# Attention on one core: who multiplies the softmax rows by their reciprocals

## The chip, the cores and the metric

The kernel runs on one core of a Trainium2 chip. The metric is the device time of one launch in microseconds (us), median of several runs; less is better. Engines are named as in the profile: PE (TensorE), DVE (VectorE), ACT (ScalarE), POOL (GpSimd) and SP (SyncE, which issues the DMAs). Each engine works through its own instructions strictly in the order in which they are written, and waits at an instruction whose semaphore has not yet reached the wanted count.

## The reference, cut to what matters

Two layers: a gated Conformer convolution module, then gated multi-head latent attention, for 512 prompt positions and 32 sample positions. The part that matters here, per head:

```python
s = (einsum('bthc,bsc->bhts', q_lat, c) + einsum('bthr,bsr->bhts', q_rope, kr)) * ATTN_SCALE
s = where(allowed, s, -inf)
p = softmax(s, axis=-1)
o = einsum('bhts,bsc->bthc', p, c)      # then up-projected, gated with silu(z), projected out
```

So every row of scores is exponentiated, and divided by its sum, before it meets the values.

## The kernel before, in words

Attention is cut into 36 items (`NITEM`), nine for each of four groups of four heads (`NG`, `NS`). An item s of 0 to 7 is two heads by 128 query rows by n keys, n being 128, 256, 384 or 512 (`P * (s % 4 + 1)`); item 8 of a group is the 32 sample rows of all four heads stacked in one tile, 288 keys. A loop over 38 steps runs the items as a pipeline on PE, DVE and ACT, each of which has its own written order. In step i

- PE does: `transposes(i-2)` (line 1765, the probabilities turned through the identity), the first projection task of the step (`gtask`), `scores(i)` (line 1744), `values(i-2)` (line 1785), the second projection task of the step;
- DVE does: `pt_evac(i-2)` (its half of the turned probabilities out of PSUM, line 1263), the evacuation of the first task if it is DVE's, `normalise(i-1)` (reciprocal, line 1271, and the multiplication of the probabilities in SBUF, line 1274), `maxima(i)` (lines 1247 and 1251), `gated(i-2)`, the evacuation of the second task if it is DVE's;
- ACT does: `pt_evac(i-2)` (line 872), the evacuations of **both** tasks of the step where they are ACT's (`gevac`, lines 839, 842, 846), `exps(i)` (line 862, with the row sums), and in some steps the rounding of a weight unit (`hi`, line 447).

The projection tasks of head group g+1 (queries, keys and values; `GTASKS`, `STEP_TASKS`) are dealt out among the steps of group g, one or two to a step. Which engine empties a task's PSUM bank is fixed in `group_task`: the non-rotary queries ("nope"), the first halves of keys and the odd value tiles go to ACT, the rest to DVE. By these tables the **second** task of a step is ACT's in steps 13, 16, 18, 25, 26, 28 and 30 of those from step 10 on; from step 32 on there are no tasks.

The semaphores around the change: `transposes(i)` waits for `prob_done`; `exps(i)` waits for the negated maxima (`max_done`) and for `transposes(i-2)`; `values(i)` waits for both halves of `pt_evac(i)` and for `exps(i+1)`. POOL forms the low halves of weight units (`lo`, line 453) when ACT's `hi` is done.

Of the kernel before, what the change touches and what calls it, by code (L numbers as in the profile page):

```python
# [31 lines left out]
ACT = mybir.ActivationFunctionType  # L32
AX_X = mybir.AxisListType.X

P = 128
# [14 lines left out]
SKEYS = KEYS - SEQ  # L50
# [80 lines left out]
NS = 9  # L131
NITEM = NG * NS
# [3 lines left out]
def item(i):  # L136

    g, s = divmod(i, NS)
    return g, LAST_ORDER[s] if g == NG - 1 else s
# [7 lines left out]
for i in range(STEPS):  # L147
    n = PROLOGUE + sum(map(len, STEP_TASKS))
    STEP_TASKS.append([t for t in range(n, n + (1 if i % 4 == 3 else 2)) if t < NG * NTASK])
ACT_PT = NITEM - 5  # L150

AHEAD = {0: (10,), 1: (11,), 6: (12,), 7: (13,), 9: (14,), 10: (15,), 11: (16, 17), 15: (18,), 16: (19,), 19: (20,), 20: (21,), 21: (22, 23),
         24: (24,), 25: (25,), 28: (26,), 29: (27,), 30: (28,), 31: (29,), 33: (30,), 34: (31,)}
# [27 lines left out]
def task_bank(n):  # L181

    return 4 + n % 4 if n < PROLOGUE else 6 + n % 2
# [47 lines left out]
def build(nc, x_t, state_t, ckv_t, ckr_t, w_in, w_ao, w_kv, w_bi, w_qb, w_kb, w_bo, vecs_d, cc_d, ss_d, krs_d,  # L231
          y_out, conv_out, c_out, kr_out):
    ctx = ExitStack()
    with ctx:
        def sem(name):
            return ctx.enter_context(nc.semaphore(name))

        def keep(name, shape, dt=F32, side="left"):
            return ctx.enter_context(nc.sbuf_tensor(name, shape, dt, side=side))

        def region(side, *specs):
# [21 lines left out]
        rowsum = keep("rowsum", [P, 2, 2])  # L263
        rinv = keep("rinv", [P, 2, 2])
# [66 lines left out]
        o_evac, osq_done, hsq_done, xn_hi = sem("o_evac"), sem("osq_done"), sem("hsq_done"), sem("xn_hi")  # L331
        p_evac, psq_done, c_hi_done, qn_hi_done = sem("p_evac"), sem("psq_done"), sem("c_hi_done"), sem("qn_hi_done")
        g_evac_act, exp_done, pt_evac_act = sem("g_evac_act"), sem("exp_done"), sem("pt_evac_act")
        oe_hi, oe_lo = sem("oe_hi"), sem("oe_lo")
        oo_hi, f_evac, fsq_done = sem("oo_hi"), sem("f_evac"), sem("fsq_done")

# [9 lines left out]
        g_evac_dve, rope_done, max_done, prob_done, pt_evac_dve, att_done = (  # L346
            sem("g_evac_dve"), sem("rope_done"), sem("max_done"), sem("prob_done"), sem("pt_evac_dve"), sem("att_done"))
# [14 lines left out]
        def blk(b):  # L362
            return slice(b * HB, (b + 1) * HB)
# [9 lines left out]
        def half_of(q, b):  # L373

            return ps[:, 2 * q + b, 512 - HB:512] if b == 0 else ps[:, 2 * q + b, 0:HB]
# [90 lines left out]
        def cols(w, c, n=P):  # L466
            return w[0][:, c:c + n], w[1][:, c:c + n]
# [77 lines left out]
        def _(act):  # L545
# [162 lines left out]
            for n in range(2 * KD):  # L708
                b, k = divmod(n, KD)
                act.wait_ge(ln_norm, n + 1)  # L710
                if n >= 2:
                    act.wait_ge(yz_full, n - 1)
                nc.scalar.activation(silu_out(n), y[:, k, blk(b)], ACT.Silu, bias=vecs[:, V_BLN + k:V_BLN + k + 1],
                                     scale=vecs[:, V_GLN + k:V_GLN + k + 1]).then_inc(ln_silu, 1)
# [96 lines left out]
            for p in range(ZTASK, len(TASKS3)):  # L811
                evac_p(p)
                i = p - ZTASK
# [14 lines left out]
            def gevac(n):  # L828

                g, i = divmod(n, NTASK)  # L830
                kind, m, half, eng = GTASKS[i]
                if eng != "act":
                    return
                bank = task_bank(n)
                act.wait_ge(g_done, n + 1)
                slot0 = GH * (g % 2) + 2 * m
                if kind == "nope":
                    for e in range(2):
                        last = nc.scalar.activation(qT[0:NOPE, slot0 + e, blk(half)], ps[64 * e:64 * e + 64, bank, 0:HB], ACT.Copy)
                elif kind == "k":  # L840
                    for e in range(2):
                        last = nc.scalar.activation(kT[0:NOPE, slot0 + e, 400 * half:400 * half + 400],
                                                    ps[64 * e:64 * e + 64, bank, 0:400], ACT.Copy)
                else:
                    rows = min(P, KEYS - P * m)
                    last = nc.scalar.activation(vt[0:rows, KT * (g % 2) + m, :], ps[0:rows, bank, 0:GH * VH], ACT.Copy)
                last.then_inc(g_evac_act, 1)
# [6 lines left out]
            def exps(i):  # L854

                s = item(i)[1]
                act.wait_ge(max_done, i + 1)
                if i >= 2:
                    act.wait_ge(pt_done, i - 1)
                n, heads = (P * (s % 4 + 1), 2) if s < 8 else (SKEYS, 1)  # L860
                for e in range(heads):
                    last = nc.scalar.activation(probs[:, i % 2, e, 0:n], ps[:, 2 * (i % 2) + e, 0:n], ACT.Exp,  # L862
                                                bias=negmax[:, i % 2, e:e + 1], scale=SCALE,
                                                accum_out=rowsum[:, i % 2, e:e + 1])
                last.then_inc(exp_done, 1)

            def pt_evac(i):

                s = item(i)[1]
                n = P * (s % 4 + 1) if s < 8 else 2 * P  # L870
                act.wait_ge(pt_done, i + 1)
                nc.scalar.activation(pT[:, 0, 0:n], ps[:, 4, 0:n], ACT.Copy).then_inc(pt_evac_act, 1)

            for i in range(STEPS):
                tasks = STEP_TASKS[i]
                if i >= 2 and i - 2 < ACT_PT:
                    pt_evac(i - 2)
                for n in tasks:
                    gevac(n)
                if i < NITEM:  # L880
                    exps(i)
                if i in O_EARLY_AT:
                    act.wait_ge(att_done, O_EARLY_DONE)
                    act.wait_ge(scores_done, 2 * O_EARLY_DONE)
                for k in O_EARLY_AT.get(i, ()):
                    nc.scalar.activation(o_hi[:, k, blk(0)], zs[:, k, blk(0)], ACT.Copy).then_inc(oe_hi, 1)
                for u in AHEAD.get(i, ()):
                    hi(act, U_G + u)
# [29 lines left out]
        def _(dve):  # L918
            self_count = [0]

            def link(ins):

                self_count[0] += 1
                ins.then_inc(dve_self, 1)
                return self_count[0]
# [80 lines left out]
            for j in range(KD):  # L1006
                last = j == KD - 1
# [246 lines left out]
            def pt_evac(i):  # L1254

                s = item(i)[1]
                dve.wait_ge(pt_done, i + 1)
                if i >= ACT_PT:
                    n = P * (s % 4 + 1) if s < 8 else 2 * P
# [7 lines left out]
            def normalise(i):  # L1267
                s = item(i)[1]
                n, heads = (P * (s % 4 + 1), 2) if s < 8 else (SKEYS, 1)
                dve.wait_ge(exp_done, i + 1)  # L1270
                at = link(nc.vector.reciprocal(rinv[:, i % 2, 0:heads], rowsum[:, i % 2, 0:heads]))
                dve.wait_ge(dve_self, at)
                for e in range(heads):
                    last = nc.vector.tensor_scalar(probs[:, i % 2, e, 0:n], probs[:, i % 2, e, 0:n],  # L1274
                                                   rinv[:, i % 2, e:e + 1], None, ALU.mult)
                last.then_inc(prob_done, 1)
# [244 lines left out]
        def _(pe):  # L1521
# [27 lines left out]
            for j in range(KD):  # L1549
                if j == 0:  # L1550
                    for b in range(NB):
                        for k in range(KD):
# [5 lines left out]
                            for t in range(2):  # L1558
                                last = mm3(half_of(t, b), cols(slot(k), P * t), act_hi[:, k, blk(b)],
                                           act_lo[:, k, blk(b)], k == 0, k == KD - 1)  # L1560
                                if b and k == KD - 1:
                                    last.then_inc(mt_done, 1)
                for i in range(2 if j == 0 else 0, 3):
# [9 lines left out]
                    for k in range(KD):  # L1573
# [3 lines left out]
                        for b in range(NB):  # L1577
                            last = mm3(half_of(t % 2, b), w, act_hi[:, k, blk(b)], act_lo[:, k, blk(b)],
                                       k == 0, k == KD - 1)
# [49 lines left out]
            for k in range(KD):  # L1629
                pe.wait_ge(yz_lo, k + 1)  # L1630
                for m in range(O_FIRST):
                    last = product(m, U_AO, m, 0, [k])
# [26 lines left out]
            for p, (kind, m, b) in enumerate(TASKS3):  # L1659
# [5 lines left out]
                if kind == "kv" and m == KL:  # L1665
                    for k in range(KD):
                        last = mm3(ps[0:2 * ROPE, p % 4, 0:HB], cols(slot(U_KV + k), LORA, 2 * ROPE),
                                   act_hi[:, k, blk(b)], act_lo[:, k, blk(b)], k == 0, k == KD - 1)
# [84 lines left out]

            def transposes(i):
                s = item(i)[1]
                pe.wait_ge(prob_done, i + 1)
                if i == 0:
                    wait_evacs(PROLOGUE)
                if i >= 1:
                    pe.wait_ge(pt_evac_act, min(i, ACT_PT))  # L1760
                    pe.wait_ge(pt_evac_dve, i)
                if s < 8:
                    for e in range(2):
                        for t in range(s % 4 + 1):
                            last = nc.tensor.transpose(ps[:, 4 + e, P * t:P * t + P], probs[:, i % 2, e, P * t:P * t + P], ident[:])  # L1765
                else:
                    for t in range(3):
                        n = min(P, SKEYS - P * t)
                        last = nc.tensor.transpose(ps[0:n, 4 + t // 2, P * (t % 2):P * (t % 2) + P],
                                                   probs[:, i % 2, 0, P * t:P * t + n], ident[:])  # L1770
                last.then_inc(pt_done, 1)

            def values(i):

                g, s = item(i)
                pe.wait_ge(pt_evac_act, min(i + 1, ACT_PT))
                pe.wait_ge(pt_evac_dve, i + 1)
# [78 lines left out]
            for k in range(O_EARLY, KD):  # L1856
                pe.wait_ge(oo_lo, k - O_EARLY + 1)
                for n in range(4):
                    last = fproduct(n, [k])
# [93 lines left out]
```

## Time and profile before

| | |
|---|---|
| median of 3 runs | 597.37 us (596.7 to 597.7) |
| profiled execution | 596.86 us, its span 595.1 us |
| granted TensorE clock, mean | 0.985 |
| attention's items in the span | about 371 to 535 us |
| items 9 to 35 | about 413 to 535 us |

Times in rows are us from the start of the span. In the timeline a row is: start, duration of the row's instructions together, engine, line, operation, output <- inputs, shape, count, and in brackets the idle time of the engine before it with what ended that idle time. What a matmul row gives as duration contains a modelled end, so PE rows overlap.

### The profile page before, as it was taken

To read this page: it belongs to the slowest core of one execution; us is meant where nothing else is said; L and a number is where in the kernel's file an instruction comes from. 1 tells how busy PE (TensorE), PEld (TensorE's weight loads), DVE (VectorE), ACT (ScalarE), POOL (GpSimd) and SP (SyncE) were. 2 spreads that over 40 slices of the span, in tenths; PEclk is the share of its full clock that TensorE was granted. 3 is DMA by queue.
4 is the path that set the end of the run, shared out by engine and by line. 5 is a ranking of instruction groups with operands and counts; after the bars stand their busy time and mean duration, and the time that the engine had idled before them with its cause. 6 is when DMAs were issued, how large, how long until landed. Compare 5 with 4: busy or idle time off the path is not lost.

```text
span 595.1 us, 10872 instructions
## 1 busy us (share of the span) xinstructions
PE 539.4 (91%) x4060; PEld 492.9 (83%) x4060; DVE 425.3 (71%) x837; ACT 304.4 (51%) x732; POOL 303.6 (51%) x281
## 2 busy tenths in 40 slices
PE   0999999989897699989999998999999999899992
PEld 0899999989856699978999997787778778579992
DVE  4886999999998966797668112756777876883144
ACT  6754565385466883664336325345544455537220
POOL 4748978898899760673738731101301301426034
PEclk9999999999999799999999999899999999999997
DMA  7433133213305410341133322030030040111003
GB/s 253 116 86 104 43 107 93 85 44 108 91 1 132 132 52 1 104 128 34 36 107 109 104 79 69 3 89 19 2 90 20 0 125 20 54 54 55 1 30 122
DMA packets 31398, 43.17 MB, mean 73 GB/s; under 512 B 5841, under 2 KB 21745, under 8 KB 31345
## 3 DMA queue, kind: packets, MB, share of 16 engines
q1 hardware_dynamic: 31344, 42.47, 24.3%
q8 instruction: 32, 0.52, 0.4%
q14 instruction: 22, 0.17, 0.1%
HBM read 37.25 MB, written 3.10 MB: 68 GB/s over the span
## 4 chain that ended last, share of the span: by engine, by line
PE 56%; DVE 29%; ACT 5%; issue 4%; SPq 3%; DMA 2%; POOL 1%; DVEq 0%; POOLq 0%; ACTq 0%
PE ps L462 14%; PE ps L464 13%; PE ps L463 13%; DVE ps L1025 13%; PE ps L1744 4%; PE ps L1785 3%; PE ps L1765 2%; DVE ps L952 2%; DVE probs L1274 1%; ACT probs L862 1%; PE ps L1719 1%; DVE rowmax L1247 1%; SPq L518 1%; PE ps L1616 1%; DMA xT<-x_t 1%
## 5 line engine op out<-in xcount | busy, mean ns | idle before, releaser
L453 POOL TENSOR_TENSOR rlow_lo<-stage,rlow_hi 128x384 fp32r<-128x384 f32 (+2 forms) x88 | 98.1, 1128 | 197.7 <-ACT rlow_hi L447 197.7
L462 PE MATMUL ps<-act_hi,rlow_hi 128*128 128x272 f32 (+1 forms) x368 | 110.4, 300 | 13.9 <-issue 6.6
L1025 DVE SCALAR_TENSOR_TENSOR ps<-v,vecs,ps 128x574 f32<-128x574 f32 x162 | 118.4, 812 | 0.0
L462 PE MATMUL ps<-act_hi,rtop_hi 128*128 128x272 f32 x384 | 112.1, 292 | 3.8 <-DVE v L996 2.2
L464 PE MATMUL ps<-act_hi,rtop_lo 128*128 128x272 f32 x384 | 111.1, 289 | 0.0
L463 PE MATMUL ps<-act_lo,rtop_hi 128*128 128x272 f32 x384 | 110.5, 288 | 0.0
L464 PE MATMUL ps<-act_hi,rlow_lo 128*128 128x272 f32 (+1 forms) x368 | 107.7, 293 | 0.0
L463 PE MATMUL ps<-act_lo,rlow_hi 128*128 128x272 f32 (+1 forms) x368 | 107.6, 292 | 0.0
L462 PEld LDWEIGHTS ps<-act_hi,rlow_hi 128*128 128x128 f32 (+1 forms) x368 | 70.2, 191 | 16.7 <-issue 8.2
L453 POOL TENSOR_TENSOR rtop_lo<-stage,rtop_hi 128x384 fp32r<-128x384 f32 (+1 forms) x56 | 64.2, 1166 | 25.3 <-ACT rtop_hi L447 25.3
L462 PEld LDWEIGHTS ps<-act_hi,rtop_hi 128*128 128x128 f32 x384 | 72.3, 188 | 5.2 <-DVE v L996 2.7
L463 PEld LDWEIGHTS ps<-act_lo,rtop_hi 128*128 128x128 f32 x384 | 72.4, 188 | 0.1
L464 PEld LDWEIGHTS ps<-act_hi,rtop_lo 128*128 128x128 f32 x384 | 72.2, 188 | 0.0
L463 PEld LDWEIGHTS ps<-act_lo,rlow_hi 128*128 128x128 f32 (+1 forms) x368 | 70.4, 191 | 0.2
L464 PEld LDWEIGHTS ps<-act_hi,rlow_lo 128*128 128x128 f32 (+1 forms) x368 | 70.1, 191 | 0.0
L862 ACT ACTIVATE probs<-ps,negmax 128x128 f32<-128x128 f32 (+4 forms) x68 | 35.1, 522 | 44.8 <-DVE negmax L1251 44.4
L1380 POOL TENSOR_TENSOR part<-prod,part 128x574 f32<-128x574 f32 x41 | 53.9, 1316 | 2.6 <-ACT prod L602 1.2
L447 ACT ACTIVATE rlow_hi<-stage 128x384 fp32r<-128x384 f32 (+2 forms) x88 | 46.6, 551 | 9.0 <-DMA stage<-w_in 3.7
L602 ACT ACTIVATE prod<-v,vecs 128x574 f32<-128x574 f32 x57 | 42.1, 764 | 6.7 <-DVE v L996 4.4
L1744 PE MATMUL ps<-kT,qT 100*128 100x128 f32 (+3 forms) x128 | 41.0, 442 | 2.3 <-DMA qT<-rope_r 2.2
L447 ACT ACTIVATE rtop_hi<-stage 128x384 fp32r<-128x384 f32 (+1 forms) x56 | 30.5, 561 | 11.6 <-DVE stage L439 9.4
L1247 DVE TENSOR_REDUCE rowmax<-ps 128x1 f32<-128x128 f32 (+4 forms) x68 | 30.6, 480 | 7.0 <-PE ps L1744 6.7
(191 smaller groups left out, 1220.5 us busy)
## 6 DMA issues: line engine op xcount, KB each, us to landing
stage<-w_in SPq DMA_DIRECT2D x64, 192.0 KB, 2.7
stage<-w_bi SPq DMA_DIRECT2D x24, 256.0 KB, 2.7
stage<-w_ao SPq DMA_DIRECT2D x16, 256.0 KB, 3.0
stage<-w_bo SPq DMA_DIRECT2D x16, 256.0 KB, 2.8
stage<-w_qb SPq DMA_DIRECT2D x16, 192.0 KB, 2.6
xT<-x_t SPq DMA_DIRECT2D x4, 544.0 KB, 5.8
y_out<-xT SPq DMA_DIRECT2D x16, 136.0 KB, 1.8
stage<-w_kb SPq DMA_DIRECT2D x8, 256.0 KB, 2.6
```

Source lines behind the costliest of these rows:

```text
L447: nc.scalar.activation(slot(u)[0], stage[:, u % STAGES, 0:unit_cols(u)], ACT.Copy).then_inc(hi_done, 1)
L453: nc.gpsimd.tensor_tensor(l, stage[:, u % STAGES, 0:unit_cols(u)], h.bitcast(F32), ALU.subtract).then_inc(lo_done, 1)
L462: nc.tensor.matmul(out, wh, xh, start=start, stop=False)
L463: nc.tensor.matmul(out, wh, xl, start=False, stop=False)
L464: return nc.tensor.matmul(out, wl, xh, start=False, stop=stop)
L602: nc.scalar.activation(prod[:, i % PRODS, :], v[:, j % 2, w:w + CCOLS], ACT.Copy, scale=vecs[:, V_DW + WIDTH * j + w:V_DW + WIDTH * j + w ...
L862: last = nc.scalar.activation(probs[:, i % 2, e, 0:n], ps[:, 2 * (i % 2) + e, 0:n], ACT.Exp, bias=negmax[:, i % 2, e:e + 1], scale=SCALE, ...
L1025: ins = nc.vector.scalar_tensor_tensor(out=dst, in0=src, scalar=tap, in1=dst, op0=ALU.mult, op1=ALU.add)
L1247: at = link(nc.vector.reduce_max(rowmax[:, i % 2, e:e + 1], ps[:, 2 * (i % 2) + e, 0:n], axis=AX_X))
L1380: nc.gpsimd.tensor_tensor(p, prod[:, i % PRODS, :], prod[:, 0, :] if i == 1 else p, ALU.add).then_inc(padd_done, 1)
L1744: nc.tensor.matmul(ps[:, bank, 0:n], qT[0:QK, h, q:q + P], kT[0:QK, h, 0:n], start=True, stop=True).then_inc(scores_done, 1)
L1785: last = nc.tensor.matmul(ps[64 * e:64 * e + 64, out_bank(i), 0:P], vt[:, v0 + t, col:col + VH], pT[:, e, P * t:P * t + P], start=t == 0, ...
```

## The change

From item 9 on (`ACT_NORM = NS`, that is from the second head group) DVE only forms the reciprocals and signals `rinv_done`. The multiplication of the probabilities becomes one ACT instruction per head, a Copy with the reciprocal as per-row scale, in place. On ACT it stands in step i, after the evacuations of the step's tasks and ahead of `exps(i)`, and handles item i-1. PE's transposes wait for `prob_done_act` from item 9 on.

```diff
+ACT_NORM = NS
...
+            def normalise(i):
+
+                s = item(i)[1]
+                n, heads = (P * (s % 4 + 1), 2) if s < 8 else (SKEYS, 1)
+                act.wait_ge(rinv_done, i - ACT_NORM + 1)
+                for e in range(heads):
+                    last = nc.scalar.activation(probs[:, i % 2, e, 0:n], probs[:, i % 2, e, 0:n], ACT.Copy,
+                                                scale=rinv[:, i % 2, e:e + 1])
+                last.then_inc(prob_done_act, 1)
...
                 for n in tasks:
                     gevac(n)
+                if ACT_NORM < i <= NITEM:
+                    normalise(i - 1)
                 if i < NITEM:
                     exps(i)
...
                 dve.wait_ge(exp_done, i + 1)
+                if i >= ACT_NORM:
+                    nc.vector.reciprocal(rinv[:, i % 2, 0:heads], rowsum[:, i % 2, 0:heads]).then_inc(rinv_done, 1)
+                    return
...
-                pe.wait_ge(prob_done, i + 1)
+                pe.wait_ge(prob_done, min(i + 1, ACT_NORM))
+                if i >= ACT_NORM:
+                    pe.wait_ge(prob_done_act, i - ACT_NORM + 1)
```

ACT's queue in steps 16 and 17, before (`pT` is `pt_evac`, `vt` and `qT` are the two tasks' evacuations, `probs,rowsum` the exponentials):

```order
L872 ACTIVATE pT<-ps 128x256
L846 ACTIVATE vt<-ps 128x256
L839 ACTIVATE qT<-ps 64x272 x2
L862 ACTIVATE probs,rowsum<-ps,negmax 128x512 x2
L447 ACTIVATE rlow_hi<-stage 128x384
L872 ACTIVATE pT<-ps 128x384
```

The exponentials stand right behind the evacuation `qT` here. The same place of ACT's queue in the changed kernel, whose line numbers are a few higher:

```order
L884 ACTIVATE pT<-ps 128x256
L848 ACTIVATE vt<-ps 128x256
L841 ACTIVATE qT<-ps 64x272 x2
L875 ACTIVATE probs<-probs,rinv 128x384 x2
L864 ACTIVATE probs,rowsum<-ps,negmax 128x512 x2
L449 ACTIVATE rlow_hi<-stage 128x384
L884 ACTIVATE pT<-ps 128x384
```

The multiplication of item 15 stands behind the evacuation `qT` of the step's second task.

DVE's queue in step 16, before:

```order
L1263 COPY pT<-ps 128x256
L1271 RECIPROCAL rinv<-rowsum 128x2
L1274 TENSOR_SCALAR probs<-probs,rinv 128x384 x2
L1247 TENSOR_REDUCE rowmax<-ps 128x1 x2
L1251 TENSOR_SCALAR negmax<-rowmax 128x2
```

The multiplication of item 15 stands between the reciprocal and the row maxima of item 16. In the changed kernel DVE has at this place:

```order
L1277 COPY pT<-ps 128x256
L1286 RECIPROCAL rinv<-rowsum 128x2
L1261 TENSOR_REDUCE rowmax<-ps 128x1 x2
L1265 TENSOR_SCALAR negmax<-rowmax 128x2
```

The row maxima follow the reciprocal at once. PE's order is the same in both kernels.

## Rows read from the trace of the kernel before

**Rows 1.** The page's first part: busy us, share of span, instructions.
```profile
span 595.1 us, 10872 instructions
PE 539.4 (91%) x4060; PEld 492.9 (83%) x4060; DVE 425.3 (71%) x837; ACT 304.4 (51%) x732; POOL 303.6 (51%) x281
```
**Rows 2.** Windows: stretch, length, busy of PE, PEld, DVE, ACT, POOL, PEclk, DMA.
```profile
418.00:512.00 94.00, 91.04 (x719) 72.98 (x720) 70.95 (x197) 46.73 (x143) 16.50 (x14) 1.00 0.17 46
518.00:524.00 6.00, 4.11 (x45) 2.97 (x46) 5.23 (x12) 3.27 (x10) 3.07 (x3) 1.00 0.27 84
370.00:375.00 5.00, 3.58 (x18) 3.51 (x19) 1.41 (x5) 2.91 (x7) 1.05 (x2) 0.79 0.06 15
```
**Rows 3.** Waits, 418 to 535: who waited for whom, total us, times, longest.
```profile
PE ps L1785 <- ACT pT L872: 3.7, 5, 1.9
PE ps L1765 <- DVE probs L1274: 1.0, 2, 0.6
```
**Rows 4.** Timeline of PE: transposes that open steps 14, 17, 19, 26, 27, 29, 31.
```profile
435.11 1.09 PE L1765 MATMUL ps<-ident,probs 128*128 128x128 f32 x8 [0.33 <-DVE probs L1274]
448.66 0.82 PE L1765 MATMUL ps<-ident,probs 128*128 128x128 f32 x6
457.93 0.49 PE L1769 MATMUL ps<-ident,probs 128*128 128x128 f32 x3
489.79 0.82 PE L1765 MATMUL ps<-ident,probs 128*128 128x128 f32 x6
495.09 1.03 PE L1765 MATMUL ps<-ident,probs 128*128 128x128 f32 x8
502.70 0.38 PE L1765 MATMUL ps<-ident,probs 128*128 128x128 f32 x2
511.34 0.82 PE L1765 MATMUL ps<-ident,probs 128*128 128x128 f32 x6
```
**Rows 5.** Timeline of ACT: second-task evacuations of steps 13, 16, 18, 25, 26, 28, 30.
```profile
434.82 0.80 ACT L839 ACTIVATE qT<-ps 64x272 f32<-64x272 f32 x2 [3.60 <-PE ps L464]
448.86 0.80 ACT L839 ACTIVATE qT<-ps 64x272 f32<-64x272 f32 x2 [2.62 <-PE ps L464]
458.13 0.39 ACT L846 ACTIVATE vt<-ps 128x256 f32<-128x256 f32 x1 [2.88 <-PE ps L1721]
489.99 0.38 ACT L846 ACTIVATE vt<-ps 128x256 f32<-128x256 f32 x1 [1.59 <-PE ps L1721]
495.29 0.80 ACT L839 ACTIVATE qT<-ps 64x272 f32<-64x272 f32 x2 [2.01 <-PE ps L464]
502.89 0.38 ACT L846 ACTIVATE vt<-ps 128x256 f32<-128x256 f32 x1 [3.33 <-PE ps L1721]
511.54 0.38 ACT L846 ACTIVATE vt<-ps 128x256 f32<-128x256 f32 x1 [3.14 <-PE ps L1721]
```
**Rows 6.** Groups by form: ACT copies in SBUF with a per-row scale (busy, mean ns).
```profile
L662 ACT ACTIVATE kr<-mean_b,vecs 128x128 f32<-128x128 f32 x6 | 1.9, 389 | 0.0
L602 ACT ACTIVATE prod<-v,vecs 128x574 f32<-128x574 f32 x57 | 42.1, 764 | 6.7 <-DVE v L996 4.4 <-POOL part L1380 2.3
```
**Rows 7.** Timeline of PE and ACT: wait of `values(30)`, and the copy it waits for.
```profile
520.09 0.44 PE L1785 MATMUL ps<-pT,vt 128*64 128x128 f32 x4 [1.89 <-ACT pT L872]
...
519.45 0.59 ACT L872 ACTIVATE pT<-ps 128x512 f32<-128x512 f32 x1
```
**Rows 8.** Timeline of DVE: two multiplications of 512 keys; POOL beside the second.
```profile
434.17 0.88 DVE L1274 TENSOR_SCALAR probs<-probs,rinv 128x512 f32<-128x512 f32 x2
...
451.36 1.63 DVE L1274 TENSOR_SCALAR probs<-probs,rinv 128x512 f32<-128x512 f32 x2
...
451.61 1.09 POOL L453 TENSOR_TENSOR rlow_lo<-stage,rlow_hi 128x384 fp32r<-128x384 f32 x1 [4.83 <-ACT rlow_hi L447]
```
**Rows 9.** Groups by form, DVE, 418 to 535: the multiplications (busy us, mean ns).
```profile
L1274 DVE TENSOR_SCALAR probs<-probs,rinv 128x512 f32<-128x512 f32 x12 | 8.1, 716 | 0.2
L1274 DVE TENSOR_SCALAR probs<-probs,rinv 128x384 f32<-128x384 f32 x12 | 6.8, 609 | 0.2
L1274 DVE TENSOR_SCALAR probs<-probs,rinv 128x256 f32<-128x256 f32 x12 | 3.9, 370 | 0.2
L1274 DVE TENSOR_SCALAR probs<-probs,rinv 128x128 f32<-128x128 f32 x12 | 2.9, 283 | 0.2
L1274 DVE TENSOR_SCALAR probs<-probs,rinv 128x288 f32<-128x288 f32 x3 | 1.7, 553 | 0.1
```

More of the change, by code:

```diff
@@ L333, in build @@
         g_evac_act, exp_done, pt_evac_act = sem("g_evac_act"), sem("exp_done"), sem("pt_evac_act")
+        prob_done_act, rinv_done = sem("prob_done_act"), sem("rinv_done")
         oe_hi, oe_lo = sem("oe_hi"), sem("oe_lo")
```

## The prediction, made before the changed kernel ran

> **What bounds the kernel now.** I read the page first: PE is busy 91% of the 595.1 us span, DVE 71%, ACT 51% [rows 1]. Those are averages over stages, so I cut out the stretch in which the changed steps run. From 418 to 512 us PE is busy 91.0 of 94 us at a granted clock of 1.00, DVE 71.0 and ACT 46.7 [rows 2]: PE is the bound there, and what counts is every wait that PE itself gets. The waits view says how little PE waits now between 418 and 535 us: 3.7 us in five waits for ACT's copies of the turned probabilities, and 1.0 us in two waits for the multiplication that is moved [rows 3]. So DVE's multiplication, at 23.4 us of busy time for items 9 to 35 (sum of the five groups) [rows 9], is nearly all hidden behind PE, and its removal as such can give PE back hardly more than that 1.0 us, or 4.7 us if the waits for ACT went too.
>
> **What moves.** ACT gets the multiplication at a later point of the step than DVE had it. DVE multiplied item i-1 after the step's first task; ACT does so after the evacuations of both tasks. Where the second task is ACT's, ACT cannot begin before PE has finished that task, and the very next thing that PE has in its queue is the transposes of item i-1, which now wait for ACT. Before, PE ran from the task straight into the transposes: in six of the seven places the row of the transposes shows no wait, and they start even before the evacuation of the task does (448.66 against 448.86 in step 16, 495.09 against 495.29 in step 26) [rows 4, 5]. In the changed kernel PE must sit through evacuation plus multiplication. That happens in steps 13, 16, 18, 25, 26, 28 and 30.
>
> **What one multiplication costs on ACT.** The trace has the same form, a Copy in SBUF with a per-row scale: 128x128 takes 0.389 us, 128x574 takes 0.764 us, and six of the former fill 1.9 us, so the next begins about 0.09 before the last has ended [rows 6]. The slope is 0.375/446 = 0.00084 us a column, hence 0.39, 0.50, 0.52, 0.60 and 0.71 us for 128, 256, 288, 384 and 512 keys. An item of two heads takes twice that less 0.09: 0.69, 0.90, 1.12 and 1.33; the sample item, one instruction, 0.52. PE starts 0.05 after an ACT result (519.45 + 0.59 = 520.04, then 520.09) [rows 7].
>
> **The seven stalls.** Each is the end of the evacuation [rows 5] (for the single `vt` copies 0.09 earlier, by the overlap just read), plus the item's multiplication, plus 0.05, less the start of the transposes now [rows 4].
> Step 13, 512 keys: 435.62 + 1.33 + 0.05 = 437.00, less 435.11: 1.89.
> Step 16, 384 keys: 449.66 + 1.12 + 0.05 = 450.83, less 448.66: 2.17.
> Step 18, 288 keys: 458.43 + 0.52 + 0.05 = 459.00, less 457.93: 1.07.
> Step 25, 384 keys: 490.28 + 1.12 + 0.05 = 491.45, less 489.79: 1.66.
> Step 26, 512 keys: 496.09 + 1.33 + 0.05 = 497.47, less 495.09: 2.38.
> Step 28, 128 keys: 503.18 + 0.69 + 0.05 = 503.92, less 502.70: 1.22.
> Step 30, 384 keys: 511.83 + 1.12 + 0.05 = 513.00, less 511.34: 1.66.
> The sum is 12.05 us. The 0.33 that PE waits for DVE in step 13 is in its term already.
>
> **What hides elsewhere.** In the other steps from 10 on, the second task is DVE's or missing, so ACT has its multiplication done while PE is still in scores, values or that second task. I cost those at nothing. The cover is thinnest in steps 15, 17 and 22, where ACT's or DVE's evacuation of a longer first task comes late; I put 0 to 1 us on the three together.
>
> **Queued behind the moved instruction.** On ACT the exponentials of item i, the rounding of weights and the next copy `pT` follow it, and PE's values wait for that copy. Where PE is late by 1.7 to 2.2 us but ACT only by one multiplication (about 1.1), PE's old waits for that copy shrink, so a part of the stalls comes back. There are 3.7 us of such waits, 1.89 of them at 520.09 [rows 3, 7]. The bound from the one side is that none comes back, because ACT's copy moves as far as PE does; from the other that all 3.7 do. On DVE the maxima now follow the reciprocal at once, which lets exponentials start earlier where they are bound by DVE. I take 0.4 to 0.8 at each of the waits, about 2.1 in all, and 0.5 of it lost again in steps 15, 17 and 22: 1.6 back. The tail from step 32 on has no tasks, and there DVE's work before each exponential becomes shorter while ACT's becomes longer; I count it as even.
>
> **A rule that speaks for the change.** DVE's multiplication of 512 keys takes 0.88 us alone and 1.63 us when a POOL subtraction of weights runs beside it [rows 8]. The Trainium skill, "SBUF — State Buffer", section "Who interferes with whom", says that a VectorE instruction in a mode that uses two ports shares a port pair with GpSimd and that the later of the two is blocked for the whole instruction, and that ScalarE has ports of its own. The trace agrees. By this rule the move to ACT removes such blocking. What that is worth in time I read from the waits: the blocked items appear in PE's waits with no more than the 1.0 us above [rows 3], so it changes a rival's price, not the sum.
>
> **A rule that speaks against it.** Two heads of 512 keys cost 0.88 us on DVE undisturbed [rows 8] and 1.33 on ACT by the estimate above. The Trainium skill, "ScalarE: Activation LUTs", section "Rules for kernel authors", says to give multiplications to VectorE. If only that difference told, the seven steps would lose about 0.4 us each, 3 us in all; the order of the queue makes it 12.
>
> **The sum.** 12.05 - 1.6 = 10.45 us on the profiled execution's 596.86 us: 607.3. The median of the runs is 0.5 above the profiled one, so I say 607.8.
>
> **Rivals.**
> DVE is the hidden bound (faster). If the multiplication on ACT were done before PE reaches the transposes everywhere, PE's waits for DVE and for the copies behind ACT would go: 1.0 + 3.7 = 4.7 us, 592.7 us. It decides at one point: whether the multiplication starts before the second task has ended. For it: DVE's blocking by POOL, and 71 of 94 us busy. Against it: ACT's order, which the evacuation of the second task heads. 4%.
> Only the price of the instruction counts. PE's starts may lag its queue so that the evacuation hides behind something that I do not see; then 3 us, 600.4 us. Against it: PE's 91 of 94 us busy. 8%. Should PE's slack there swallow even that, the time stays within 0.2% of before, about what a measurement of this kernel can tell from no change; 2% of the 8 for that.
> TensorE's clock falls in the gaps. From 370 to 375 us, after PE had waited several us for its first scores, the granted clock is 0.79; from 518 to 524, with a wait of 1.89 us in it, it is 1.00 [rows 2, 7]. My gaps are of the second kind, 1 to 2.4 us, but there are seven. Were the clock 0.9 over the 80 us from step 13 on, PE's work would be 9 us longer: 616 us. 6%.
>
> **Range and chances.** The forecast has 82%. Its own bounds: nothing returned and 1 us more in the thin steps gives 596.86 + 13.05 = 609.9, and instructions 0.1 us longer each add 1.3 over the seven steps, 611.2; everything returned gives 605.2 + 0.5 less, with instructions 0.1 shorter, 603.9. I reach a little towards the second rival and take 602.5 to 611.5. Faster by over 0.2%: 0.04; within: 0.02; slower: 0.94.
>
> **What would show it.** Right: in the changed trace PE waits for ACT's multiplication ahead of the transposes in the seven steps named, 1 to 2.4 us each and 10 to 12 in all, and hardly in others; in step 16 the order on ACT reads evacuation, multiplication, exponentials without a gap, and PE idles beside the first two. ACT's busy time rises by about 6 x (0.69 + 0.90 + 1.12 + 1.33) + 3 x 0.52 = 26 us, DVE's falls by about 23, and no DVE row is stretched by POOL in the multiplications of items 9 on. PE's wait at 520.09 shrinks. Wrong: if PE's waits at those seven places stay under 0.5 us, the stall is not there; if the granted clock between 430 and 512 us falls under 1.00, the third rival has part of it; if ACT's instructions are far from 0.39 to 0.71 us, the term is mis-sized.

## The result, and the profile after

The changed kernel takes 611.84 us (median of 4 runs, 609.57 to 611.98) against 597.54 us before, ratio 1.0224 with a 95% interval of 1.0206 to 1.0241. A second set of runs gave 610.33 us and 1.0216 (1.0192 to 1.0240). It is slower, as forecast; the forecast of 607.8 us was too small by 2.5 to 4 us, and the first median lies 0.3 us above the upper end of the range. The profiled execution took 609.57 us, span 607.8: 12.7 us more span than before.

The page after, as in [rows 1]:

```profile
span 607.8 us, 10899 instructions
PE 541.8 (89%) x4060; PEld 494.8 (81%) x4060; DVE 404.7 (67%) x786; ACT 328.9 (54%) x783; POOL 302.6 (50%) x281
```

DVE is rid of 20.6 us of work and ACT has 24.5 us more, about what was said (23 and 26). From 418 to 512 us PE was busy 91.0 of 94 us before [rows 2]; now the same stretch reads:

```profile
418.00:512.00 94.00, 83.94 (x662) 67.61 (x662) 49.40 (x140) 57.42 (x158) 13.28 (x12) 0.98 0.13 41
```

PE lost 7 us of work in it and does the rest later. Where PE stands idle is seen in the seven transposes of [rows 4], in the same order:

```profile
435.96 1.06 PE L1784 MATMUL ps<-ident,probs 128*128 128x128 f32 x8 [2.15 <-issue]
451.67 1.47 PE L1784 MATMUL ps<-ident,probs 128*128 128x128 f32 x6 [1.94 <-issue]
463.23 0.52 PE L1788 MATMUL ps<-ident,probs 128*128 128x128 f32 x3 [0.94 <-issue]
496.68 0.85 PE L1784 MATMUL ps<-ident,probs 128*128 128x128 f32 x6 [1.52 <-issue]
504.33 1.06 PE L1784 MATMUL ps<-ident,probs 128*128 128x128 f32 x8 [2.16 <-issue]
513.20 0.66 PE L1784 MATMUL ps<-ident,probs 128*128 128x128 f32 x2 [1.10 <-issue]
525.13 0.85 PE L1784 MATMUL ps<-ident,probs 128*128 128x128 f32 x6 [1.52 <-issue]
```

Six of these had no idle time before. The profile names no releaser ("issue") here, but ACT's timeline in step 16 shows what PE waits for (columns as in [rows 5]):

```profile
449.77 0.79 ACT L841 ACTIVATE qT<-ps 64x272 f32<-64x272 f32 x2 [2.74 <-PE ps L466]
450.46 1.11 ACT L875 ACTIVATE probs<-probs,rinv 128x384 f32<-128x384 f32 x2
451.60 0.69 ACT L864 ACTIVATE probs<-ps,negmax 128x512 f32<-128x512 f32 x1
```

ACT sat idle for 2.74 us until PE had finished the second task, then evacuated it and multiplied until 451.57, and PE's transposes began at 451.67. The multiplication itself was not late for want of the reciprocal: it stood behind `qT`. At all seven places PE starts 0.10 us after the end of ACT's multiplication (worked out from the timelines), so what the profile leaves unnamed is this wait.

The instruction's price by form, 411 to 548 us (busy, mean ns, idle before):

```profile
L875 ACT ACTIVATE probs<-probs,rinv 128x512 f32<-128x512 f32 x12 | 8.0, 714 | 2.3 <-DVE rinv L1286 2.3
L875 ACT ACTIVATE probs<-probs,rinv 128x384 f32<-128x384 f32 x12 | 6.7, 606 | 1.7 <-DVE rinv L1286 1.7
L875 ACT ACTIVATE probs<-probs,rinv 128x256 f32<-128x256 f32 x12 | 5.4, 498 | 0.7 <-DVE rinv L1286 0.7
L875 ACT ACTIVATE probs<-probs,rinv 128x128 f32<-128x128 f32 x12 | 4.1, 392 | 0.9 <-DVE rinv L1286 0.9
```

These are 0.39, 0.50, 0.61 and 0.71 us, where 0.39, 0.50, 0.60 and 0.71 were worked out from [rows 6].

How the delay grows can be read by matching the starts of the same instruction in the two traces (after less before, us; worked out from the rows of the transposes and values of each item; a number alone is the item whose transposes start, "values 15" the start of that item's values):

```
item whose transposes start     9     11    12    14    15    values 15  17    23    24    25    27     values 27  29     35
after less before            -0.61 -0.97  0.86  0.93  3.01   4.19      5.30  5.19  6.89  9.24  10.50  12.11     13.79  12.70
```

The steps at the seven places are 1.83, 2.08, 1.11, 1.70, 2.35, 1.26 and 1.68: 12.01 us. Within items 15 and 27, between transposes and values, another 1.18 and 1.61 us appear, though PE waits for nobody there. About 1.5 us come back in the other stretches (0.36 up to item 11, 1.09 after item 29, 0.04 net between). In item 15 an old wait of PE for ACT's copy, 0.37 us at 451.97, is gone as well, so what comes back is nearer 1.9 us and the extra jump there nearer 1.55.

The -0.61 was there before the first changed step. It comes from the stretch from 370 to 375 us, which had a granted clock of 0.79 in the kernel before [rows 2] and has 1.00 in this execution, behind the same wait of PE for a DMA. The rows are of the kernel before, then of the changed one:

```profile
371.42 0.68 PE L1744 MATMUL ps<-kT,qT 100*128 100x128 f32 x4 [2.16 <-DMA qT<-rope_r]
371.61 0.68 PE L1761 MATMUL ps<-kT,qT 100*128 100x128 f32 x4 [2.17 <-DMA qT<-rope_r]
370.00:375.00 5.00, 3.39 (x22) 3.32 (x23) 1.93 (x6) 3.09 (x7) 1.04 (x2) 1.00 0.07 17
```

The two extra jumps are the clock. The stretch with item 15's transposes and the one with item 27's, columns as in [rows 2]:

```profile
449.00:455.00 6.00, 4.06 (x22) 3.87 (x21) 0.63 (x2) 4.03 (x10) 1.00 (x1) 0.73 0.09 35
...
509.00:521.00 12.00, 10.90 (x69) 8.61 (x69) 5.51 (x16) 6.38 (x19) 1.97 (x2) 0.86 0.08 24
```

The granted clock is 0.73 and 0.86 of full speed on average, so a part of either stretch ran at the lower of the two levels, 1.2 GHz, right behind idle times of 1.94 and 1.10 us; before, the whole of 418 to 512 us had 1.00. One can also see it in the rows: the six transposes at 451.67 take 1.47 us where the same six took 0.82 [rows 4].

### The profile page after: what moved, and what is told of

It reads as the page before. It is cut to its first block, busy times and chain, and to the rows that moved or that the text cites. A ratio compares the mean times of both kernels' runs of the same rounds, so it can differ in the third digit from the quotient of the medians.

```text
span 607.8 us, 10899 instructions
## 1 busy us (share of the span) xinstructions
PE 541.8 (89%) x4060; PEld 494.8 (81%) x4060; DVE 404.7 (67%) x786; ACT 328.9 (54%) x783; POOL 302.6 (50%) x281
## 4 chain that ended last, share of the span: by engine, by line
PE 59%; DVE 24%; issue 6%; ACT 5%; SPq 3%; POOL 2%; DMA 2%; POOLq 0%; DVEq 0%; ACTq 0%
PE ps L464 14%; PE ps L466 14%; PE ps L465 14%; DVE ps L1039 11%; PE ps L1761 4%; PE ps L1804 3%; PE ps L1784 3%; DVE ps L966 2%; POOL part L1397 1%; PE ps L1736 1%; SPq L520 1%; PE ps L1633 1%; ACT probs L864 1%; DVE y L949 1%; DMA xT<-x_t 1%
```

## The experiments

Each is the changed kernel with one edit. Experiments 1 to 4, 5 to 7 and 8 each have their own runs of the kernel before, and the ratio is to those. The kernel before itself varies with its mean granted clock, from about 597 us at 0.985 to 598.5 to 599 at 0.980 in experiments 1 to 7, so differences of a few tenths of a per cent have to be read beside the clock.

**1. ACT multiplies ahead of the second evacuation.** In the steps other than the seven nothing moves.

```diff
-                for n in tasks:
+                for n in tasks[:1]:
                     gevac(n)
                 if ACT_NORM < i <= NITEM:
                     normalise(i - 1)
+                for n in tasks[1:]:
+                    gevac(n)
```

> ACT keeps all 27 items' multiplications, but does each one before the evacuation of the step's second task instead of behind it; only steps 13, 16, 18, 25, 26, 28 and 30 differ from the changed kernel. Theory (the order of ACT's queue makes seven stalls of PE): the waits of PE ahead of the transposes in those steps go, 12 us and the clock's part with them, and the time is that of the kernel before less what the freed DVE gives back: 593.5 to 597.5 us. Rival (ACT is too slow for the work wherever it stands): stays above 603. Rival (the lower clock has a cause of its own): about 600, with the granted clock still low near 450 and 510 us.

Measured: 596.96 us against 598.03, ratio 0.9986 (0.9976 to 0.9996). The whole loss is gone with seven exchanges in ACT's queue, all multiplications still on ACT. That it is 0.14% faster than before is not shown to come from the change: its runs had a mean clock of 0.985 against 0.982, at the same clock both kernels take about 597 us, and between the transposes of items 9 and 35 the two profiled executions agree within 0.1 us. The same place as above:

```profile
446.07 1.13 ACT L875 ACTIVATE probs<-probs,rinv 128x384 f32<-128x384 f32 x2
448.93 0.80 ACT L841 ACTIVATE qT<-ps 64x272 f32<-64x272 f32 x2 [1.73 <-PE ps L466]
449.75 0.69 ACT L864 ACTIVATE probs<-ps,negmax 128x512 f32<-128x512 f32 x1
```

ACT multiplies in time in which it would be idle, and PE's transposes start at 448.73 without a wait, ahead of the evacuation:

```profile
448.73 0.82 PE L1786 MATMUL ps<-ident,probs 128*128 128x128 f32 x6
```

**2. The seven items back on DVE, the other twenty on ACT.** The semaphore counts, cut here, follow the list.

```diff
+ACT_ITEMS = [k for k in range(NS, NITEM) if k not in (12, 15, 17, 24, 25, 27, 29)]
...
-                if ACT_NORM < i <= NITEM:
+                if i - 1 in ACT_ITEMS:
                     normalise(i - 1)
```

> The changed kernel, but the seven items whose multiplication stood behind a second task of ACT (12, 15, 17, 24, 25, 27, 29) are multiplied on DVE as before; the other 20 from item 9 on stay on ACT. Theory: no stalls, 594 to 598 us; the other 20 multiplications cost nothing. Rival (ACT's longer instructions cost time everywhere): above 600.

Measured: 596.75 us, ratio 0.9984 (0.9972 to 0.9997). Twenty multiplications on ACT cost nothing in sum; the seven, where the changed kernel has them, cost it all.

**3. Matmuls in the gaps.** PE stays busy ahead of the seven waits.

```diff
+FILL = {12: 14, 15: 13, 17: 5, 24: 10, 25: 15, 27: 6, 29: 10}
...
+                for _ in range(FILL.get(i, 0)):
+                    nc.tensor.matmul(ps[:, 4, 0:HB], c_hi[:, 0, 0:P], qn_hi[:, 0, 0:HB], start=True, stop=True)
                 if i >= ACT_NORM:
                     pe.wait_ge(prob_done_act, i - ACT_NORM + 1)
```

> The changed kernel with 73 matmuls of 128x272 that nobody reads (0.126 us apart, 9.2 us of work) put into PE's queue ahead of the seven waits, so that PE is not idle there; the stalls stay as long. Theory (of the 14 us, 12 are the stalls and the rest is the clock that falls after them): the granted clock stays 1.00 from 430 to 530 us, profiled span about 605, timed 606 to 608.5 us. Rival (the extra is a longer wait, not the clock): no change, 611 to 612.5 us.

Measured: 607.24 us against 598.03, ratio 1.0159 (1.0138 to 1.0180); span of the profiled execution 605.7, mean clock 0.985. The stretches that had 0.73 and 0.86:

```profile
449.00:455.00 6.00, 5.73 (x50) 5.11 (x49) 0.99 (x4) 4.33 (x11) 0.80 (x1) 1.00 0.18 44
...
509.00:521.00 12.00, 11.69 (x88) 8.84 (x88) 7.23 (x21) 6.38 (x19) 2.54 (x2) 1.00 0.14 38
```

Work that nobody needs made the kernel faster than the unfilled one by 0.6% (1.0159 against 1.0216 to 1.0224), 3.4 to 3.9 us by the ratios. The spans of the profiled executions differ by 2.1 us, but this one has the lower clock of 370 to 375 us again (0.79), as the kernel before. Between the transposes of items 9 and 35 the delay is 10.4 us here and 13.3 in the changed kernel: 2.9 us. The seven steps of the delay stay, at 11.7 us in all against 12.01, and the jump in item 27 is gone; in item 15 the 0.37 us come back instead of a jump.

**4. One head multiplied instead of two.**

```diff
-                for e in range(heads):
+                for e in range(1):
```

> The changed kernel, but ACT multiplies the first head of each item alone; the second head's probabilities stay unnormalised. Theory: six of the seven stalls lose one instruction, 0.62, 0.51, 0.51, 0.62, 0.30 and 0.51 us, 3.07 us in all, and the clock falls less: 606 to 609 us. Rival (the stall is the evacuation and the hand-over, the instruction's length does not tell): above 611 us.

Measured: 603.16 us, ratio 1.0092 (1.0074 to 1.0110), 3 us under the low end of the expectation. The idle time ahead of the transposes of items 15 and 25:

```profile
451.78 0.85 PE L1784 MATMUL ps<-ident,probs 128*128 128x128 f32 x6 [1.44 <-issue]
...
501.13 1.06 PE L1784 MATMUL ps<-ident,probs 128*128 128x128 f32 x8 [1.54 <-issue]
```

They are 0.50 and 0.62 us shorter, one instruction less 0.09, and so are the others: 3.03 us over the seven, 3.07 expected. What the expectation left out is that the clock would stay at 1.00 in all of 411 to 548 us, which is about 3 us of the profiled span, and that step 22 would gain 0.6. Span 601.7, 6.1 under the changed kernel's.

**5. The changed kernel again.**

> The changed kernel once more, unaltered. Its timed runs lay about 2.3 us above its profiled execution (611.9 against 609.6). Theory (the stalls are the same in every execution, what differs is how much of the clock falls after them): the seven waits ahead of the transposes are again 2.3, 2.1, 1.1, 1.7, 2.3, 1.3 and 1.7 us within 0.1, and the span differs only with the mean granted clock: at 0.976 to 0.978 about 610 us. Rival: the waits themselves are longer in the slower executions.

Measured: 610.33 us, ratio 1.0216; profiled execution 608.93, clock 0.983. PE's starts ahead of the seven waits leave gaps of 2.32, 2.11, 1.10, 1.68, 2.32, 1.26 and 1.69 us beyond what the instruction takes (measured from start to start, 0.16 to 0.17 us more than the idle times in the rows), each within 0.01 of those of the first profile. The clock fell otherwise:

```profile
449.00:455.00 6.00, 4.06 (x29) 3.87 (x28) 1.25 (x5) 4.04 (x10) 0.42 (x1) 0.89 0.16 44
455.00:470.00 15.00, 14.06 (x120) 11.02 (x119) 6.86 (x22) 8.74 (x26) 1.59 (x2) 0.93 0.01 1
509.00:521.00 12.00, 10.90 (x77) 8.38 (x75) 6.50 (x19) 6.83 (x22) 2.53 (x2) 1.00 0.07 24
```

Here the lower level came later behind the gap of step 16 and not at all near 510 us. So the waits are the same in every execution seen, and which of them the clock answers is not. Of the slowest executions (611.9 us, mean clock 0.976 to 0.978) there is no profile; that their 2.3 us are the clock too fits their means, and is not shown row by row.

**6. As experiment 1, with items 12 and 21 on DVE.**

```diff
+ACT_ITEMS = [k for k in range(NS, NITEM) if k not in (12, 21)]
```

> As the kernel with ACT's multiplication ahead of the second evacuation, and besides items 12 and 21 multiplied on DVE again: there the reciprocal itself comes late, behind rotary evacuations on DVE, and PE waits 0.99 and 1.30 us for ACT's 1.33 us where it waited 0.49 and 0.79 for DVE's 0.88. Theory: 0.5 us each, 595.5 to 596.8 us. Rival (PE is late for another reason there, or it is given back at the next wait): equal to the kernel with ACT early, 597.

Measured: 596.36 us against 597.21, ratio 0.9977 (0.9964 to 0.9989). PE's waits at the two places, from start to start, fell from 0.99 and 1.30 to 0.50 and 0.83 us. This version is faster than the kernel before by 0.1 to 0.4%, at the same mean clock of its runs (0.983); between the transposes of items 9 and 35 its profiled execution gains 0.7 us.

**7. As experiment 1, each item's heads shared between ACT and DVE.**

```diff
                 act.wait_ge(rinv_done, i - ACT_NORM + 1)
-                for e in range(heads):
+                for e in range(1):
...
+                    if heads == 2:
+                        dve.wait_ge(rinv_done, i - ACT_NORM + 1)
+                        nc.vector.tensor_scalar(probs[:, i % 2, 1, 0:n], probs[:, i % 2, 1, 0:n], rinv[:, i % 2, 1:2], None,
+                                                ALU.mult).then_inc(prob_done, 1)
```

> ACT ahead of the second evacuation, but of each two-head item from 9 on ACT multiplies the first head and DVE the second, at the same time. Theory (PE is the bound, and what it waits for at steps 13 and 22 is the length of the multiplication): 0.6 us shorter at both places, 595.3 to 597 us. Rival (DVE's half is again blocked by POOL's subtractions and delays the maxima): 597 to 598.5 us.

Measured: 596.30 us, ratio 0.9979 (0.9964 to 0.9993). The waits at steps 13 and 22 fell to 0.39 and 0.70. By the timed runs it cannot be told apart from experiment 6. Its profiled execution gains 1.8 us between the transposes of items 9 and 35, and its runs had a lower mean clock (0.98 against 0.983), so it may be the better of the two; that is not settled.

**8. Nobody multiplies.**

```diff
-                if ACT_NORM < i <= NITEM:
-                    normalise(i - 1)
...
-                    pe.wait_ge(prob_done_act, i - ACT_NORM + 1)
+                    pe.wait_ge(rinv_done, i - ACT_NORM + 1)
```

> From item 9 on nobody multiplies: DVE forms the reciprocals, PE's transposes wait for the reciprocals alone, the probabilities stay unnormalised. It does the removing half of the change without the adding half, and so shows all that freeing DVE can be worth. Theory (DVE's multiplication was hidden behind PE): 1 to 4.7 us below the kernel before, 592.5 to 596.5 us, and no more than about 3 us below the kernel with ACT early. Rival (DVE, with its blocking by POOL, was the hidden bound): 10 us or more below, under 588 us.

Measured: 593.90 us against 598.75, ratio 0.9927 (0.9913 to 0.9941), 4.4 us less by the ratio. That is the most that the removing half can be worth, and a part of it may be the clock of the runs, 0.984 in the mean against 0.981 for the kernel before: the profiled executions differ by 2.3 us of span, and by 2.6 between the transposes of items 9 and 35. PE's waits in that kernel, columns as in [rows 3]:

```profile
PE ps L1802 <- ACT pT L884: 2.9, 4, 1.5
...
PE ps L1810 <- ACT pT L884: 0.7, 1, 0.7
```

The 1.0 us of waits for DVE is gone and the waits for ACT's copies are a little shorter, no more: DVE's 23.4 us [rows 9] were mostly hidden.

## Why the prediction was right in its mechanism and short in its size

**The bound.** Right. PE sets the pace from 418 to 512 us, and freeing DVE alone gives 2.6 us by the profiles and 4.4 by the timed runs (experiment 8), inside the 1.0 to 4.7 read from the waits. The waits view has two more waits of 0.7 us each that the prediction left out; they are there in the changed kernel and in experiments 1 and 8 too, so nothing hangs on them.

**The place of the stall.** Right, and shown by intervention: exchanging ACT's order at the seven places removes the loss (experiment 1), and so does giving those seven items back (experiment 2).

**The seven terms.** 1.89, 2.17, 1.07, 1.66, 2.38, 1.22 and 1.66 were worked out; 1.83, 2.08, 1.11, 1.70, 2.35, 1.26 and 1.68 were measured; 12.05 against 12.01 in all. The instruction's length has the share that was given it (experiment 4). That the sum is right to 0.04 us is in part luck: PE starts 0.10 us after ACT and not 0.05, 0.35 us more over the seven, and at the three places with `qT` the multiplication begins 0.1 us before the evacuation ends, 0.3 us less.

**What comes back.** 1.6 was taken, about 1.5 was measured, or 1.9 with the 0.37 us in item 15. Of the thin steps only step 22 shows a loss: PE's idle time there grew from 0.63 to 1.14 us, the 0.5 that was put on the three together. PE's wait at 520.09 [rows 7], 1.89 us, became 1.09 in the changed kernel:

```profile
532.67 0.77 PE L1804 MATMUL ps<-pT,vt 128*64 128x128 f32 x10 [1.09 <-ACT pT L884]
```

**The step that failed: the clock.** The prediction gave the lower clock 6% as a rival and nothing in the sum, on the strength of one stretch that kept 1.00 through a wait of 1.89 us [rows 2, 7]. One wait that the clock did not answer says nothing on seven. The other stretch, 370 to 375 us at 0.79, was set apart as one behind a wait of several us. The row at 371.42 shows 2.16 us (with 0.64 us more at 367.92), less than the 2.38 forecast for step 26, so the trace before already had a gap of this size with the lower clock behind it. The sign that the prediction named for this rival came: from 430 to 512 us the granted clock is 0.98 in the changed kernel. Measured, the term is 2.8 us in the first profile (3.2 with the 0.37 us in item 15), and 3.4 to 3.9 us in the timed runs by experiment 3. With it the sum is 596.86 + 12.05 - 1.6 + 2.8 = 610.1 for the profiled execution, which took 609.57; the -0.61 from ahead of the change, also the clock's, is most of what is left. The rival as it was put, 9 us on top, was too large: the clock falls for a few us behind some gaps, not for the 80 us in which they lie.

**The rule on shared ports.** The Trainium skill, "SBUF — State Buffer", section "Who interferes with whom", has the later of a VectorE instruction in a two-port mode and a GpSimd instruction blocked for the whole of the other. The trace before agrees: the multiplications of items 9 to 35 that are stretched, nine in all, each run beside a POOL subtraction, as in [rows 8]. What that is worth at most is shown by experiment 8, which takes all these multiplications away, blocking included, and gains 4.4 us. A row that is 0.75 us longer than its twin is not 0.75 us of time.

**The faster rival.** Its condition was that ACT multiplies before the second task ends. Experiment 1 makes that true, and gives at most 0.14% and not the 4.7 us of that rival. PE's waits for ACT's copies fell from 3.7 us [rows 3] to 1.7, but its waits ahead of the transposes grew from 1.0 to 2.7; of that 0.5 us each at steps 13 and 22, for ACT's 1.33 us in place of DVE's 0.88:

```profile
PE ps L1786 <- issue: 2.7, 5, 1.1
PE ps L1806 <- ACT pT L884: 1.7, 3, 1.1
```

## What to carry to other kernels

When work is moved to an engine with idle time, ask first what stands ahead of it in that engine's queue and who waits for the result; idle time behind a wait for the bounding engine cannot be used by work that is queued behind that wait. Put the moved instruction ahead of the wait, and only then compare lengths. Where a change opens gaps on TensorE, put a term for the clock into the sum, even if one such gap in the trace before went unanswered.

## What the runs showed of the hardware that was not expected

Behind idle times of 1.94 and 1.10 us in a stretch that is otherwise full the granted clock was at the 1.2 GHz level for a part of the next few us, 0.73 over 6 us at the worst, while longer gaps in the same execution, up to 2.16 us, went unanswered. Of two executions with the same gaps within 0.01 us one lost the clock behind both of these, the other behind the first alone, and the same wait of 2.16 to 2.17 us near 371 us had 0.79 behind it in one execution and 1.00 in another. Matmuls whose result nobody reads, put into the gaps, brought the clock back to 1.00 and 2.9 us with it by the profiles, 3.4 to 3.9 by the timed runs. As the rows of other stages had said, ACT's Copy in SBUF with a per-row scale took 0.39 us for 128 columns and 0.71 for 512, the two heads overlapped by about 0.1 us.
